# First modulation split into scale and shift in a hybrid GLA and convolution block on eight cores

## The chip, the cores and the metric

The kernel runs as one program on all 8 cores of one Trainium2 chip. Each of the four sequences is given to two cores: the first 17 subtiles of 128 positions go to an even core, the last 15 to an odd one. The metric is the device time in microseconds (us) of the slowest core. Engines: TensorE (PE) multiplies matrices into PSUM, of which the kernel uses eight banks; VectorE (DVE) and ScalarE (ACT) move and change data; GpSimd (POOL) issues the weight loads; SyncE (SP) issues other transfers.

## The reference

```
mod = silu(c) @ w_ada + b_ada              # (B, 6D)
shift1, scale1, gate1, shift2, scale2, gate2 = split(mod)
h = rmsnorm(x, norm1_w) * (1 + scale1) + shift1
q, k, v, g, lr, cb, cc, cx, ga, gb = split(h @ w_in)
log_a = log_sigmoid(lr @ w_gate_up + b_gate) / 16
o = gla_chunked(q / sqrt(128), k, v, log_a)          # 4 heads
y_a = (rmsnorm(o, gla_norm_w) * silu(g)) @ w_proj_a
y_b = (cb * conv3(cc * cx)) @ w_proj_b
x = x + gate1 * ((sigmoid(ga) * y_a + sigmoid(gb) * y_b) @ w_out)
h2 = rmsnorm(x, norm2_w) * (1 + scale2) + shift2
x = x + gate2 * (relu(h2 @ w_mlp1)**2 @ w_mlp2)
return rmsnorm(x, final_norm_w)
```

D is 1024, there are 4 sequences of 4096 positions.

## The kernel before

Two programs stand in one file. Even cores (names that end in `_a`) take tiles of 4, 4, 3, 3 and 3 subtiles. Odd cores (`_b`) first run a short pass over the other half's positions (only lr, k and a product with the activations) to get the state that enters their half, then tiles of 4, 4, 4 and 3. The writer records operations with what they read and write; `schedule` then places them, by costs that it assumes for each operation, on five in-order engine queues; a wait holds all that stands behind it in its queue. `AV` is an operation that the planner may give to ACT or to DVE.

What matters here is the start of an even core. POOL issues the loads of the first tile's four subtiles (`xb_a`) and of `wlrs_a`, then, in the order of `plan()`, four chunks of `w_ada` (1024 KB each in SBUF, cast to bf16 on the way; the loads' slots are `wsl_a`, their semaphores `w0` to `w3`), then the k and q weights as float32 (`w32k_a`, `w32q_a`, 2048 KB each). Later it issues the second tile's `xb_a` and, when slots 2 and 3 come free, the two v weights. Chunks 0 and 1 of `w_ada` give shift1, 2 and 3 scale1. `ada(ci)` multiplies one chunk by silu(c), 32 products of one column, and DVE adds the bias into `modT`. When all four are there, `mod_finish` makes `a1T` = (1 + scale1) * norm1_w. The normalized activations (`xnb_a`, made on DVE in `xscale`) have been transposed into four PSUM banks by then (`hold`); ACT and DVE move them out as h = x * a1T + shift into `hT_a`.

From `hT_a` come, in this order: the low-rank products (`lr_piece`, 8 products with `wlr`, 512 columns each), which are split into three bf16 parts on DVE; the gates (`gate_pieces`: one product with `wg` per head, exp and ln on ACT into `Bt_a`, a scan on DVE); k for four heads (`k_piece`), q for four heads (`q_piece`), each multiplied by an exponential of the gates on the way out, k also transposed (`ktr`). The first subtile's k and q are also computed in float32 from `h32T_a` (`special_front`: 8 float32 transposes of `xn_a`, 8 moves on DVE): 128 columns of each head are float32 products with `w32k_a` and `w32q_a`, the other 384 are bf16 products with weights that were cast on ACT and DVE (`cast`). Then v, and the next tile's transposes (`tr_piece`) and gates lie woven between the chunked attention of the tile before (`gla_pieces`).

Of the kernel before, what the change touches and what calls it, by code (L numbers as in the profile page):

```python
# [7 lines left out]
BF16 = mybir.dt.bfloat16  # L8
# [278 lines left out]
def build_nc():  # L287
# [22 lines left out]
    with ExitStack() as es:  # L310
# [22 lines left out]
        rso = sb("rso", [128, 16], F32)  # L333
        ks = sb("ks", [128, 4], F32)
# [12 lines left out]
        def record(P, place, first):  # L347
# [24 lines left out]
            h32T = B("h32T", [8, 128], F32, oA + 8 * KB)  # L372
            junk = B("junk", [1024], BF16, oA + 12 * KB)
# [117 lines left out]

            made = [0]
# [23 lines left out]
            def rec_load(j, after=()):  # L516
                name, i = plan_[j]
                if first and name in ("k", "q"):
                    return
                n = 3072 if name == "c" else 4096  # L520
                src, dst = W[name][i], wsl[j % NW].t[:, 0:n]
                P.op("pool", lambda e: e.dma_start(out=dst, in_=src), list(after), [("w", j % NW)], dma=f"w{j % NW}", cost=6.1 * n / 4096)  # L522
# [10 lines left out]
            def use(name, i):  # L533
                j = wi[0]
                wi[0] += 1
                assert plan_[j] == (name, i), (plan_[j], name, i)
# [27 lines left out]
            for j in range(4):  # L564
                rec_load(j)
            if first:
                for dst, name, sem in ((w32k, "k", "c6"), (w32q, "q", "c5")):
                    P.op("pool", lambda e, dst=dst, name=name: e.dma_start(
                        out=dst.t[:, :, :].rearrange("p k c -> p (k c)"), in_=W[name][0]), [], dst.k(), dma=sem, cost=6.1)
# [86 lines left out]
            def tr_piece(T, kc):  # L656
                xn, h_ = xn_of(T), hbuf(T)

                def f():
                    _, pk, pb = bank()  # L660
                    TR([(pb[:, s * 128:(s + 1) * 128], xn.t[:, s, kc * 128:(kc + 1) * 128]) for s in range(T.n)], xnk(T), pk)
                    rd = pk + ["a1T", ("modT", 0), ("modT", 4)]
                    AV(h_.t[:, kc, :], pb[:, 0:T.w], rd, h_.k((kc * T.w, T.w)), scale=a1T[:, kc:kc + 1], bias=modT[:, kc:kc + 1])
                return (0.25, f)

            def lr_piece(T):

# [81 lines left out]
            def kprev(T, h):  # L749
                h_, w = hbuf(T), T.w  # L750

                def f():
                    p_, pk, _ = bank()
                    MM([(p_[:, 0:w], wk_[:, kc, h * 128:(h + 1) * 128], h_.t[:, kc, :], kc == 0, kc == 7) for kc in range(8)],
                       wkk + h_.k(), pk)
                    e2, e2k = e2p[h]
                    i = T.i * 4 + h
                    Vstt(kdT[0].t[:, h, 0:w], p_[:, 0:w], 1.0, e2, ALU.mult, ALU.mult, pk + e2k,
                         kdT[0].k((h * 512, w)) + [("ksp", T.i)], accum_out=ksp[:, i:i + 1])
                return (1.73, f)  # L760
# [39 lines left out]
            def special_front():  # L800
                for half in range(2):
                    p_, pk, _ = bank()
                    TR([(p_[:, j * 128:(j + 1) * 128], xn32.t[:, (half * 4 + j) * 128:(half * 4 + j + 1) * 128]) for j in range(4)],
                       xn32.k() + identf.k(), pk, idn=identf.t)
# [9 lines left out]
            T0 = seq[0]  # L814
# [22 lines left out]
            for ci in range(4):  # L837
                ada(ci)
# [5 lines left out]
            mod_finish(1)  # L844
            h0 = hbuf(T0)
            for kc in range(8):
                pb, pk = hold[kc // 2]
                o = pb[:, kc % 2 * 512:kc % 2 * 512 + T0.w]
                rd = pk + ["a1T", ("modT", 0), ("modT", 4)]
                wr = h0.k((kc * T0.w, T0.w))  # L850
                if kc // 2 % 2:
                    Vts(h0.t[:, kc, :], o, a1T[:, kc:kc + 1], modT[:, kc:kc + 1], ALU.mult, ALU.add, rd, wr)
                else:
                    A(h0.t[:, kc, :], o, AF.Identity, rd, wr, scale=a1T[:, kc:kc + 1], bias=modT[:, kc:kc + 1])
            run([lr_piece(T0)])
            run(gate_pieces(T0))
            wk_, wkk = use("k", 0)
            wkk = [wkk]
            if first:
                wkk = cast("k")  # L860
                special_front()
            else:
                Vcopy(sh_bf[:, :], modT[:, 0:8], [("modT", 0), ("modT", 4)], ["shbf"])
                weights(T0)
                run(sum([[a, b] for a, b in zip(sq_pieces(seq[1]), xs_pieces(seq[1]))], []))
                xload(seq[2])
            for T in past:
# [53 lines left out]
            def k_piece(T, h):  # L921
                par, w, h_ = T.i % 2, T.w, hT[T.i]
                fine = first and T.i == 0
                w0 = 128 if fine else 0

                def f():
                    e2, e2k = tmp()
                    A(e2[:, 0:w], Bt.t[:, h, 0:w], AF.Exp, Bt.k((h * 512, w)), e2k, scale=1.0 / 16.0)
                    p_, pk, _ = bank()
                    hs = slice(h * 128, (h + 1) * 128)  # L930
                    MM([(p_[:, w0:w], wk_[:, kc, hs], h_.t[:, kc, w0:w], kc == 0, kc == 7) for kc in range(8)], wkk + h_.k(), pk)
                    if fine:
                        MM([(p_[:, 0:128], w32k.t[:, kc, hs], h32T.t[:, kc, :], kc == 0, kc == 7) for kc in range(8)],
                           w32k.k() + h32T.k(), pk)
                    Vtt(kdT[par].t[:, h, 0:w], p_[:, 0:w], e2[:, 0:w], ALU.mult, pk + e2k, kdT[par].k((h * 512, w)))
                    if fine:
                        Vtt(kd32.t[:, h, :], p_[:, 0:128], e2[:, 0:128], ALU.mult, pk + e2k, kd32.k((h * 128, 128)))
# [61 lines left out]
            def gla_pieces(T):  # L999
# [94 lines left out]
                def phaseT(s):  # L1094
                    g = T.s0 + s

                    def f():
# [5 lines left out]
                        Vcopy(og.t[:, :, s * 128:(s + 1) * 128], pb[:, :].rearrange("p (k c) -> p k c", k=8), pk,  # L1103
                              [x for kc in range(8) for x in og.k((kc * T.w + s * 128, 128))])
# [465 lines left out]
```

How the kernel before makes its waits and increments, by code:

```python
                def go(P):  # L1474
                    for (waits, fn, sem, amt) in P.streams[eng_name]:
                        for (s_, v_) in waits:
                            e.wait_ge(S[s_], v_)
                        if fn is not None:
                            fn(e).then_inc(S[sem], amt)
```

## Time and profile before

| | before |
|---|---|
| median of 3 runs | 1281.63 us (1280.64 to 1282.39) |
| profiled execution | 1279.36 us, span of its slowest core (core 6) 1277.7 us |
| spans of the even cores | 1275.8 to 1277.7 us |
| spans of the odd cores | 1247.5 to 1250.3 us |
| PE busy, all of the span | 1219.8 us (95%) |
| DVE, ACT, POOL busy | 739.7 us (58%), 403.1 us (32%), 97.0 us (8%) |

The span runs from the first to the last instruction of a core; the device time of the same execution is 1.7 us longer. Times in the rows below are microseconds from the span's start, of core 6. A group of equal instructions that follow each other is one row of a timeline, and a float32 product leaves two records.

### The profile page before, as it was taken

The page shows a single profiled execution, that of the slowest core. Times are in us where ns is not written, and L with a number is a line of the kernel's source. Part 1 is how long each engine was busy: PE and PEld are TensorE (multiplying, and loading weights), DVE is VectorE, ACT ScalarE, POOL GpSimd, SP SyncE. Part 2 cuts the span into 40 slices and gives each one's busy share as a digit, 9 for nine tenths or more (in the row PEclk, how much of TensorE's full clock was granted, in tenths as well). Part 3 has the DMA queues.
Part 4 walks back from the last instruction along what each step waited for, and adds up shares of the span by engine and source line. Part 5 has one row for each costly group of instructions (what it writes and reads, how often), then busy time and mean ns, then how long its engine had stood idle before and what let it go on. Part 6 is the DMA issues. An engine that isn't in the chain of part 4 may idle for free.

```text
span 1277.7 us, 19969 instructions; the slowest of 8 cores (1247.5 to 1277.7 us)
## 1 busy us (share of the span) xinstructions
PE 1219.8 (95%) x7036; PEld 651.3 (51%) x7036; DVE 739.7 (58%) x1230; ACT 403.1 (32%) x943; POOL 97.0 (8%) x150
## 2 busy tenths in 40 slices
PE   1599999999999999999999999999999999999996
PEld 1365665555555555555555545555445545544552
DVE  2547876776666543333333476766656656656885
ACT  2457776421111332111111255421121121122442
POOL 3003433400000000000000000000000000000000
PEclk8699999999999999999999999999999999999998
DMA  8930100533535411111122900032220330033222
GB/s 192 271 104 2 51 2 33 117 59 68 107 59 99 92 34 34 34 33 34 33 40 50 322 3 1 5 79 41 35 58 1 66 66 2 1 66 67 100 99 85
DMA packets 16025, 84.41 MB, mean 66 GB/s; under 512 B 2112, under 2 KB 2208, under 8 KB 10288
## 3 DMA queue, kind: packets, MB, share of 16 engines
q0 software_dynamic: 8784, 58.76, 23.1%
q1 hardware_dynamic: 6992, 24.03, 5.0%
q8 instruction: 60, 0.98, 0.3%
q14 instruction: 45, 0.37, 0.1%
q10 hardware_dynamic: 144, 0.26, 0.1%
HBM read 124.40 MB, written 8.91 MB: 104 GB/s over the span
## 4 chain that ended last, share of the span: by engine, by line
PE 92%; DMA 3%; DVE 2%; issue 1%; POOL 1%; ACT 1%; POOLq 0%; DVEq 0%; ACTq 0%
PE psf L478 90%; DMA wsl_a<-w_ada 2%; PE psf L488 2%; DMA wsl_a<-w_conv 1%; DVE S_a L445 0%; DVE Bt_a L471 0%; DVE tmp_a L430 0%; DVE scb_a L430 0%; POOL xb_a L556 0%; DVE x_a L430 0%; POOL wsl_a L522 0%; DVE hT_a L433 0%; ACT on_a L423 0%; POOL S_bf_a L439 0%; DVE wsl_a L460 0%
## 5 line engine op out<-in xcount | busy, mean ns | idle before, releaser
L478 PE MATMUL psf<-hT_a,wsl_a 128*128 128x384 bf16 (+1 forms) x3520 | 671.5, 347 | 1.1 <-DVE scb_a L430 0.5
L478 PEld LDWEIGHTS psf<-hT_a,wsl_a 128*128 128x128 bf16 x3520 | 343.3, 98 | 299.7 <-issue 5.3
L423 ACT ACTIVATE tmp_a<-psf 128x512 f32<-128x512 f32 (+1 forms) x280 | 149.0, 533 | 547.7 <-PE psf L478 536.1
L478 PE MATMUL psf<-wsl_a,aT_a 128*128 128x512 bf16 (+1 forms) x1096 | 240.0, 380 | 2.3 <-DVE aT_a L430 2.3
L478 PEld LDWEIGHTS psf<-wsl_a,aT_a 128*128 128x128 bf16 x1096 | 107.3, 98 | 130.1 <-issue 5.0
L430 DVE TENSOR_TENSOR aT_a<-tmp_a 128x384 bf16<-128x384 f32 (+1 forms) x160 | 97.0, 611 | 110.8 <-ACT tmp_a L423 106.4
L430 DVE TENSOR_TENSOR tmp_a<-tmp_a,psf 128x384 f32<-128x384 f32 (+1 forms) x80 | 48.6, 607 | 158.0 <-ACT tmp_a L423 158.0
L430 DVE TENSOR_TENSOR x_a<-x_a,tmp_a 128x512 f32<-128x512 f32 x171 | 117.8, 689 | 18.4 <-DVE tmp_a L430 3.7
L430 DVE TENSOR_TENSOR tmp_a<-psf,g2b_a 128x512 f32<-128x512 f32 (+1 forms) x137 | 94.0, 686 | 36.7 <-PE psf L478 36.2
L439 POOL TENSOR_SCALAR S_bf_a<-S_a,dec 128x256 bf16<-128x256 f32 x64 | 59.1, 941 | 140.7 <-DVE S_a L445 140.7
L478 PE MATMUL psf<-cbuT_a,wsl_a 128*128 128x384 bf16 (+1 forms) x320 | 65.4, 347 | 0.0
L478 PE MATMUL psf<-ogT_a,wsl_a 128*128 128x384 bf16 (+1 forms) x320 | 65.4, 347 | 0.0
L478 PE MATMUL psf<-wsl_a,hT_a 128*128 128x512 bf16 x272 | 63.6, 379 | 0.0
L445 DVE SCALAR_TENSOR_TENSOR tmp_a<-ub_a,cst,tmp_a 128x384 f32<-128x384 f32 (+1 forms) x80 | 53.5, 671 | 14.1 <-ACT tmp_a L464 6.5
L478 PE MATMUL psf<-wsl_a,zT_a 128*128 128x512 bf16 x272 | 59.5, 379 | 0.1
L464 ACT ACTIVATE tmp_a<-psf 128x384 f32<-128x384 f32 (+3 forms) x43 | 22.9, 532 | 86.3 <-PE psf L478 86.3
L445 DVE SCALAR_TENSOR_TENSOR ogT_a<-ogT_a,cst,tmp_a 128x384 bf16<-128x384 bf16 (+1 forms) x40 | 26.8, 672 | 32.2 <-ACT tmp_a L423 32.2
L478 PEld LDWEIGHTS psf<-ogT_a,wsl_a 128*128 128x128 bf16 x320 | 31.2, 98 | 27.6
L478 PEld LDWEIGHTS psf<-cbuT_a,wsl_a 128*128 128x128 bf16 x320 | 31.2, 98 | 27.6
L522 POOL DMA_DIRECT2D wsl_a<-w x16 | 8.4, 528 | 483.5 <-PE psf L478 483.5
L430 DVE TENSOR_TENSOR ub_a<-tmp_a,psf 128x384 f32<-128x384 f32 (+1 forms) x40 | 24.3, 608 | 35.9 <-PE psf L478 35.6
L478 PEld LDWEIGHTS psf<-wsl_a,zT_a 128*128 128x128 bf16 x272 | 26.4, 98 | 31.5 <-issue 0.3
(139 smaller groups left out, 840.3 us busy)
## 6 DMA issues: line engine op xcount, KB each, us to landing
wsl_a<-w POOLq DMA_DIRECT2D x16, 1024.0 KB, 9.5
wsl_a<-w_ada POOLq DMA_DIRECT2D x12, 1024.0 KB, 11.1
x_a<-x_cur SPq DMA_DIRECT2D x17, 512.0 KB, 6.2
wsl_a<-w_merge POOLq DMA_DIRECT2D x8, 1024.0 KB, 8.2
out<-x_a SPq DMA_DIRECT2D x16, 512.0 KB, 2.6
wsl_a<-w_conv POOLq DMA_DIRECT2D x8, 768.0 KB, 7.1
xb_a<-x_cur SPq DMA_DIRECT2D x9, 512.0 KB, 4.5
xb_a<-x_cur POOLq DMA_DIRECT2D x8, 512.0 KB, 19.8
```

What stands on the lines that cost most here:

```text
L423: P.op("act", lambda e: e.activation(out=out, in_=in_, func=func, **kw), r, w, cost=0.19 + 0.00083 * size(in_) + (0.2 if "accum_out" in kw ...
L430: V(lambda e: e.tensor_tensor(out=out, in0=a, in1=b, op=op), out, r, w)
L439: P.op("pool", lambda e: e.tensor_scalar_mul(out=out, in0=a, scalar1=s), r, w, cost=0.27 + 0.0026 * size(out))
L445: V(lambda e: e.scalar_tensor_tensor(out=out, in0=a, scalar=s, in1=b, op0=op0, op1=op1, **kw), out, r, w)
L464: P.op(("act", "dve"), (lambda e: e.activation(out=out, in_=in_, func=func, **kw), av), r, w, cost=(0.19 + 0.00083 * size(in_), 0.13 + 0.0 ...
L478: ins = e.matmul(out=o, lhsT=l, rhs=rh, start=st, stop=sp_)
L488: ins = e.transpose(out=o, in_=i, identity=idn[:, :])
L522: P.op("pool", lambda e: e.dma_start(out=dst, in_=src), list(after), [("w", j % NW)], dma=f"w{j % NW}", cost=6.1 * n / 4096)
```

## The change

Scale and shift are taken apart in the first tile that a core computes. The loads come in the order scale chunks (2, 3), k weight, shift chunks (0, 1), q weight. When scale1 is there, the held transposes leave PSUM multiplied by `a1T` alone, into `hTs_a`. From these, lr and k of the first tile are multiplied at once (`lr0`, `k0`) and stay in five PSUM banks. When shift1 has come, its products with `wlr` and with the k weight are made (40 products of one column, `sh_bf`), copied to `shb` (the old `ce`), and added where lr and k leave PSUM. Since q, v and later stages need h itself, the even cores transpose the first tile once more and move it out with scale and shift (`tr_piece`). The float32 transposes now wait for the shift. On odd cores the pass over the other half uses scaled activations throughout and adds the shift on the way out.

Beside it: `xscale` and the move of the transposed attention output into `ogT` become `AV`; the assumed cost of a weight load goes from 6.1 to 5.8, that of a float32 load to 5.2; `use` finds its slot by name.

```diff
 def plan():
-    p = [("ada", i) for i in range(4)] + [("k", 0), ("q", 0), ("v", 0), ("v", 1)]
+    p = [("ada", i) for i in (2, 3, 0, 1)] + [("k", 0), ("q", 0), ("v", 0), ("v", 1)]
...
-            for j in range(4):
-                rec_load(j)
...
+            rec_load(0)
+            rec_load(1)
             if first:
...
+                load32(w32k, "k", "c6")
             else:
                 rec_load(4)
+            rec_load(2)
+            rec_load(3)
+            if first:
+                load32(w32q, "q", "c5")
...
-                Vsmul(xn.t[:, s, :], xb.t[:, s, :], rstd[:, s:s + 1], xk + [("rstd", s)], xn.k((s * 1024, 1024)))
+                AV(xn.t[:, s, :], xb.t[:, s, :], xk + [("rstd", s)], xn.k((s * 1024, 1024)), scale=rstd[:, s:s + 1])
...
-                    AV(R, p_[:, 0:w], pk, lk)
-                    Vtt(r_[64:128, 0:w], p_[64:128, 0:w], R[64:128, :], ALU.subtract, pk + lk, rk)
+                    if got or T.prev:
+                        AV(R, p_[:, 0:w], pk + ["ce"], lk, scale=1.0, bias=shb[:, 4:5])
+                        Vstt(r_[64:128, 0:w], p_[64:128, 0:w], shb[64:128, 4:5], R[64:128, :], ALU.add, ALU.subtract,
+                             pk + lk + ["ce"], rk)
...
+            lr0 = lr_mm(hs, T0.w)
+            wk_, wkk = use("k", 0)
...
+            k0 = [k_mm(hs, h, 128 if first else 0, T0.w) for h in range(4)]
+            ada(0)
+            ada(1)
...
+            Vcopy(sh_bf[:, :], modT[:, 0:8], SH, ["shbf"])
+            p_, pk, _ = bank()
+            MM([(p_[:, 4:5], wlr[:, kc, :], sh_bf[:, kc:kc + 1], kc == 0, kc == 7) for kc in range(8)]
+               + [(p_[:, h:h + 1], wk_[:, kc, h * 128:(h + 1) * 128], sh_bf[:, kc:kc + 1], kc == 0, kc == 7)
+                  for h in range(4) for kc in range(8)], ["wlr", "shbf"] + wkk, pk)
+            Vcopy(shb[:, 0:5], p_[:, 0:5], pk, ["ce"])
+            run([lr_piece(T0, lr0)])
             run(gate_pieces(T0))
...
             if first:
                 special_front()
+                run([tr_piece(T0, kc) for kc in range(8)])
...
+                    p_, pk = k0[h]
                     hs = slice(h * 128, (h + 1) * 128)
+                    MM([(p_[:, 0:128], w32k.t[:, kc, hs], h32T.t[:, kc, :], kc == 0, kc == 7) for kc in range(8)],
+                       w32k.k() + h32T.k() + pk, pk)
+                    Vtt(kd32.t[:, h, :], p_[:, 0:128], e2[:, 0:128], ALU.mult, pk + e2k, kd32.k((h * 128, 128)))
+                    Vtt(kd.t[:, h, 0:128], p_[:, 0:128], e2[:, 0:128], ALU.mult, pk + e2k, kd.k((h * 512, 128)))
+                    Vstt(kd.t[:, h, 128:w], p_[:, 128:w], shb[:, h:h + 1], e2[:, 128:w], ALU.add, ALU.mult,
+                         pk + e2k + ["ce"], kd.k((h * 512 + 128, w - 128)))
...
-                        Vcopy(og.t[:, :, s * 128:(s + 1) * 128], pb[:, :].rearrange("p (k c) -> p k c", k=8), pk,
-                              [x for kc in range(8) for x in og.k((kc * T.w + s * 128, 128))])
+                        AV(og.t[:, :, s * 128:(s + 1) * 128], pb[:, :].rearrange("p (k c) -> p k c", k=8), pk,
+                           [x for kc in range(8) for x in og.k((kc * T.w + s * 128, 128))])
```

How the even core's queues read at the places that matter. PE of before, from the fourth `w_ada` chunk (slot `w3`, scale) to the float32 k products:

```order
L478 MATMUL psf<-cact_bf,wsl_a 128x1 [waits E_dve,w3]
L478 MATMUL psf<-cact_bf,wsl_a 128x1 x31
L478 MATMUL psf<-hT_a,wlr 128x512 [waits E_dve,E_act]
L478 MATMUL psf<-hT_a,wlr 128x512 x7
L478 MATMUL psf<-tmp_a,wg 128x512 [waits E_dve,g0,g1,g2,g3,g4,g5]
L478 MATMUL psf<-tmp_a,wg 128x512 x3
L478 MATMUL psf<-hT_a,wsl_a 128x384 [waits E_dve,E_act]
L478 MATMUL psf<-hT_a,wsl_a 128x384 x15
L478 MATMUL psf<-h32T_a,w32k_a 128x128 x16
```

PE of the changed kernel, from the second scale chunk (slot `w1`) to the shift's products (slots `w2`, `w3` are the two shift chunks, `hTs_a` the scaled activations):

```order
L481 MATMUL psf<-cact_bf,wsl_a 128x1 [waits w1]
L481 MATMUL psf<-hTs_a,wlr 128x512 [waits E_dve,E_act]
L481 MATMUL psf<-cact_bf,wsl_a 128x1 [waits w2]
L481 MATMUL psf<-hTs_a,wsl_a 128x384 [waits E_dve,E_act]
L481 MATMUL psf<-hTs_a,wsl_a 128x384 x31
L481 MATMUL psf<-cact_bf,wsl_a 128x1 [waits w3]
L481 MATMUL psf<-cact_bf,wsl_a 128x1 x31
L491 MATMUL psf<-identf_a,xn_a 128x128 [waits E_dve]
L491 MATMUL psf<-identf_a,xn_a 128x128 x3
L481 MATMUL psf<-sh_bf,wlr 128x1 [waits E_dve]
L481 MATMUL psf<-sh_bf,wlr 128x1 x7
L481 MATMUL psf<-sh_bf,wsl_a 128x1 x32
```

The 32 k products moved from behind the gates to ahead of the last shift chunk's products, and they stand behind those of the first shift chunk; the float32 transposes moved behind the last chunk. ACT of the changed kernel in the next stretch, from the copy of lr to the first tile's exponentials of the gates (`junk_a` is the square of the next tile's `xb_a`):

```order
L467 ACTIVATE tmp_a<-psf,ce 128x512 [waits E_dve]
L467 ACTIVATE hT_a<-psf,modT,a1T 128x512 [waits E_pe] x4
L467 ACTIVATE wsl_a<-w32q_a 128x512 [waits c5]
L426 ACTIVATE junk_a,ss<-xb_a 128x1024 [waits p0]
L426 ACTIVATE Bt_a<-psf,nbg 128x512 [waits E_pe]
L426 ACTIVATE Bt_a<-Bt_a 128x512 [waits E_act]
L426 ACTIVATE Bt_a<-psf,nbg 128x512 [waits E_pe] x2
L426 ACTIVATE Bt_a<-Bt_a 128x512 [waits E_act] x2
L426 ACTIVATE Bt_a<-psf,nbg 128x512 [waits E_pe]
L467 ACTIVATE hT_a<-psf,modT,a1T 128x512 [waits E_pe]
```

Before, the eight exponentials and logarithms stood right behind one cast of the q weight, and the eight moves into `hT_a` far ahead of them; now seven of those moves and a square stand among them or ahead.

## Rows read from the trace of the kernel before

**Rows 1.** Cores: spans and granted TensorE clock.

```profile
core 6: 1277.7 us, clock 0.982
core 7: 1250.3 us, clock 0.981
```

**Rows 2.** Stretches of core 6: us, busy of PE, PEld, DVE, ACT, POOL (instructions), PEclk, DMA.

```profile
0.00:50.50 50.50, 11.71 (x177) 8.62 (x178) 19.10 (x52) 11.42 (x24) 13.79 (x34) 0.74 0.92 232
50.50:79.40 28.90, 28.90 (x216) 22.91 (x217) 16.32 (x30) 19.66 (x43) 0.00 (x0) 0.93 0.67 167
79.40:250.00 170.60, 164.43 (x1148) 98.19 (x1147) 119.78 (x235) 115.28 (x334) 61.34 (x69) 0.99 0.18 48
```

**Rows 3.** Waits of PE: engine line <- releaser: us in total, times, longest.

```profile
PE psf L478 <- DMA wsl_a<-w_ada: 12.7, 3, 6.9
...
PE psf L478 <- DVE qdT_a L445: 1.4, 1, 1.4
```

**Rows 4.** Chain of waits at the start: start us, us, what.

```profile
7.49 29.73 DMA wsl_a<-w_ada
```

**Rows 5.** Loads issued by line 568, and their time to landing.

```profile
L568 POOL DMA_DIRECT2D w32k_a<-w_k x1: 600/600/600, 8.0 to 8.0; - x1
...
DMA to landing us min/median/max: 35.7/38.3/40.9
```

**Rows 6.** Timeline of PE: start us, us, engine, line, what [idle before].

```profile
17.50 1.94 PE L488 MATMUL psf<-identf_a,xn_a 128*128 128x128 f32 x8 [17.50 <-DVE xn_a L436]
...
31.71 0.99 PE L478 MATMUL psf<-cact_bf,wsl_a 128*128 128x1 bf16 x32 [6.92 <-DMA wsl_a<-w_ada]
37.35 0.99 PE L478 MATMUL psf<-cact_bf,wsl_a 128*128 128x1 bf16 x32 [4.65 <-DMA wsl_a<-w_ada]
42.19 3.57 PE L478 MATMUL psf<-hT_a,wlr 128*128 128x512 bf16 x8 [3.84 <-DVE h32T_a L433]
50.49 1.87 PE L478 MATMUL psf<-tmp_a,wg 128*128 128x512 bf16 x4 [4.73 <-DVE wsl_a L460]
52.15 4.01 PE L478 MATMUL psf<-hT_a,wsl_a 128*128 128x384 bf16 x16
...
59.57 2.76 PE L478 MATMUL psf<-hT_a,wsl_a 128*128 128x384 bf16 x16
62.17 3.73 PE L478 MATMUL psf<-h32T_a,w32k_a 128*128 128x128 f32 x32
...
79.42 0.39 PE L488 MATMUL psf<-ident,xnb_a 128*128 128x128 bf16 x4
```

**Rows 7.** Timeline of DVE, the first tile.

```profile
38.45 0.16 DVE L430 TENSOR_TENSOR modT<-psf,cst 128x4 f32<-128x4 f32 x1 [5.49 <-PE psf L478]
...
41.09 2.64 DVE L433 TENSOR_SCALAR h32T_a<-psf,a1T,modT 128x128 f32<-128x128 f32 x8
...
48.10 0.42 DVE L468 CAST tmp_a<-tmp_a 64x512 bf16<-64x512 f32 x1
...
49.02 0.69 DVE L430 TENSOR_TENSOR tmp_a<-tmp_a 32x512 bf16<-32x512 f32 x1
```

**Rows 8.** Timeline of ACT, the first tile.

```profile
52.33 1.15 ACT L423 ACTIVATE Bt_a<-Bt_a 128x512 f32<-128x512 f32 x2
...
60.52 1.04 ACT L423 ACTIVATE junk_a<-xb_a 128x1024 bf16<-128x1024 f32 x1
```

**Rows 9.** Timeline of PE before the last tile's attention.

```profile
213.46 0.38 PE L478 MATMUL psf<-v_a,ke_a 128*128 128x256 bf16 x2 [1.41 <-DVE qdT_a L445]
...
215.10 2.72 PE L478 MATMUL psf<-hT_a,wsl_a 128*128 128x384 bf16 x8 [0.41 <-DVE S_a L445]
```

**Rows 10.** Short stretches, columns as in Rows 2.

```profile
23.00:24.00 1.00, 0.19 (x8) 0.22 (x9) 0.00 (x0) 0.00 (x0) 0.00 (x0) 0.98 0.90 157
54.50:55.00 0.50, 0.50 (x4) 0.23 (x3) 0.50 (x1) 0.50 (x2) 0.00 (x0) 0.82 1.14 197
215.00:216.00 1.00, 0.90 (x3) 0.43 (x4) 1.00 (x3) 0.97 (x3) 1.00 (x2) 0.55 0.06 16
```

More of the change, by code:

```diff
@@ L333, in build_nc @@
         rso = sb("rso", [128, 16], F32)
+        shb = ce
+        xh = lno[:, 0:8].bitcast(BF16).rearrange("p (k j) -> p k j", j=2)
         ks = sb("ks", [128, 4], F32)
@@ L490, in TR @@
                 P.op("pe", fn, list(r) + ["ident"], w, cost=0.05 + 0.056 * len(trs))
+            T0 = seq[0]
+            SH = [("modT", 0), ("modT", 4)]
             made = [0]
@@ L521, in rec_load @@
                 src, dst = W[name][i], wsl[j % NW].t[:, 0:n]
-                P.op("pool", lambda e: e.dma_start(out=dst, in_=src), list(after), [("w", j % NW)], dma=f"w{j % NW}", cost=6.1 * n / 4096)
+                P.op("pool", lambda e: e.dma_start(out=dst, in_=src), list(after), [("w", j % NW)], dma=f"w{j % NW}", cost=5.8 * n / 4096)
             def cast(name):
@@ L533, in use @@
             def use(name, i):
-                j = wi[0]
+                j = plan_.index((name, i))
                 wi[0] += 1
-                assert plan_[j] == (name, i), (plan_[j], name, i)
                 n = 3072 if name == "c" else 4096
@@ L812, in run @@
                     f()
-            T0 = seq[0]
             for s in range(T0.n):
@@ L836, in record @@
                 hold.append((pb, pk))
-            for ci in range(4):
-                ada(ci)
+            ada(2)
+            ada(3)
+            mod_finish(1)
+            hs = hTs if first else hTp[0]
+            for kc in range(8):
+                pb, pk = hold[kc // 2]
+                o = pb[:, kc % 2 * 512:kc % 2 * 512 + T0.w]
+                wr = hs.k((kc * T0.w, T0.w))
+                if kc // 2 % 2:
+                    Vsmul(hs.t[:, kc, :], o, a1T[:, kc:kc + 1], pk + ["a1T"], wr)
+                else:
+                    A(hs.t[:, kc, :], o, AF.Copy, pk + ["a1T"], wr, scale=a1T[:, kc:kc + 1])
+            if not first:
+                for kp, (pb, pk) in enumerate(hold):
+                    o, i_ = xh[:, 2 * kp:2 * kp + 2, :], pb[:, :].rearrange("p (j c) -> p j c", j=2)[:, :, 0:2]
+                    if kp % 2:
+                        Vcopy(o, i_, pk, [("lno", 0), ("lno", 1)])
+                    else:
+                        A(o, i_, AF.Copy, pk, [("lno", 0), ("lno", 1)])
+            lr0 = lr_mm(hs, T0.w)
+            wk_, wkk = use("k", 0)
+            wkk = [wkk]
+            if first:
+                wkk = cast("k")
+            k0 = [k_mm(hs, h, 128 if first else 0, T0.w) for h in range(4)]
+            ada(0)
+            ada(1)
             if first:
@@ L843, in record @@
                 xload(seq[1], after=[("w", 3)])
[L844 to L855, printed above, removed]
+            Vcopy(sh_bf[:, :], modT[:, 0:8], SH, ["shbf"])
+            p_, pk, _ = bank()
+            MM([(p_[:, 4:5], wlr[:, kc, :], sh_bf[:, kc:kc + 1], kc == 0, kc == 7) for kc in range(8)]
[3 more added lines that the diff above has]
+            run([lr_piece(T0, lr0)])
             run(gate_pieces(T0))
-            wk_, wkk = use("k", 0)
-            wkk = [wkk]
             if first:
-                wkk = cast("k")
                 special_front()
+                run([tr_piece(T0, kc) for kc in range(8)])
             else:
-                Vcopy(sh_bf[:, :], modT[:, 0:8], [("modT", 0), ("modT", 4)], ["shbf"])
+                for j in range(2):
+                    t_, tk = tmp()
+                    Vtt(t_[:, 0:8].unsqueeze(2), xh[:, :, 1 - j:2 - j], a1T[:, :].unsqueeze(2), ALU.mult, [("lno", 0), ("lno", 1), "a1T"], tk)
+                    Vtt(hTh[:, :, j:j + 1], t_[:, 0:8].unsqueeze(2), modT[:, 0:8].unsqueeze(2), ALU.add, tk + SH, ["hTh"])
                 weights(T0)
@@ L877, in record @@
                 gs = gate_pieces(nx)
-                ks_ = [kprev(T, h) for h in range(4)]
+                ks_ = [kprev(T, h, k0[h] if T is T0 else None) for h in range(4)]
                 norm = sq_pieces(nn) + (xs_pieces(nn) if nn.i == 0 or nn.prev else [])
@@ L883, in record @@
                     run(ks_)
-                    for j in range(2):
-                        Vcopy(hTh[:, :, j:j + 1], h0.t[:, :, 1 - j:2 - j], h0.k(), ["hTh"])
                 run(kt)
@@ L928, in f @@
                     A(e2[:, 0:w], Bt.t[:, h, 0:w], AF.Exp, Bt.k((h * 512, w)), e2k, scale=1.0 / 16.0)
-                    p_, pk, _ = bank()
-                    hs = slice(h * 128, (h + 1) * 128)
[L931 to L937, printed above, removed]
+                    kd = kdT[par]
+                    if not fine:
+                        p_, pk = k_mm(h_, h, 0, w)
+                        Vtt(kd.t[:, h, 0:w], p_[:, 0:w], e2[:, 0:w], ALU.mult, pk + e2k, kd.k((h * 512, w)))
+                        return
+                    p_, pk = k0[h]
+                    hs = slice(h * 128, (h + 1) * 128)
+                    MM([(p_[:, 0:128], w32k.t[:, kc, hs], h32T.t[:, kc, :], kc == 0, kc == 7) for kc in range(8)],
[4 more added lines that the diff above has]
+                         pk + e2k + ["ce"], kd.k((h * 512 + 128, w - 128)))
                 return (1.73, f)
```

44 lines of the change are left out of this document (28 added, 16 removed).

## The prediction, made before the changed kernel ran

> **What bounds the kernel now.** First the comparison of cores: an even core, core 6, sets the end, with a span of 1277.7 us; the odd core beside it is done after 1250.3 [rows 1]. So only the even program counts; what the change does to the odd one is free up to 27 us.
>
> Then the stretches of core 6 [rows 2]. The reader is to see three things. In the first 50.5 us PE is busy for 11.7: that stretch is not PE's. From 50.5 to 79.4 it is busy for all of 28.9 us. From there to 250 it idles 170.6 - 164.4 = 6.2 us. The waits of PE name the releaser at the start: 12.7 us for chunks of w_ada [rows 3], and the chain of waits runs through that load from 7.49 to 37.22 [rows 4]. What ends last in the start is therefore the fourth load of a queue that lands one weight after another: the third chunk's products start at 31.71, the fourth's at 37.35 [rows 6], the k weight lands at 8.0 + 35.7 = 43.7, the q weight at about 8.5 + 40.9 = 49.4 [rows 5]. Behind the fourth chunk come, one after the other, the moves into h, lr (42.19), PE idle for 4.73 while lr is split, and the gates at 50.49 [rows 6].
>
> **The change, step by step, for an even core.** I follow PE to one point: the end of the first tile's float32 q products, before the next tile's transposes at 79.42 [rows 6]. One group of such transposes (0.2) lies ahead of it, so the point is 79.2.
>
> *Loads.* They keep their places in POOL's queue and change names. The k weight takes third place (31.7, by the third chunk), the shift chunks the fourth and fifth: 37.3 and 43.7. The float32 weight is twice as large in SBUF, but it took 43.7 - 37.2 = 6.5 us against 37.35 - 31.71 = 5.6 for a chunk, so I count it as a chunk and keep up to 1 us for it. The last load that the gates need lands 6.4 us later than before. That is the price of the change. The v weights are issued later, behind 37.3 and 43.7, but the queue still holds q and the second x then, so they land as before.
>
> *lr and k go into the wait.* The scale is there when the second chunk is, ahead of 31.7; lr on the scaled activations is over before the k weight comes. Its 8 casts, 7 of them on ACT at about 0.55 (the two of a 512-wide row take 1.15 [rows 8]), end at 36. But PE's queue has the first shift chunk's products ahead of the k products, so these start at 37.3 + 1.0 = 38.4. There are 32 of 384 columns. At the low clock level (1.2 GHz) 8 lr products of 512 took 3.57, so one of 384 takes 0.33; at the high one (2.4 GHz) 16 take 2.60 from start to start, 0.163 each [rows 6]. The granted clock rose at 54.7 0.82 from 54.5 to 55.0 [rows 10], 4.2 us after dense work began at 50.49. Taking the same 4.2: 13 products low, 19 high, 4.2 + 3.1 = 7.3, end at 45.7. The last shift chunk has landed at 43.7 and waits for that: its products run to 46.7, where the fourth chunk's ended at 38.3 before. I am 8.4 us behind.
>
> *From the last chunk to the gates.* Before, 50.49 - 38.34 = 12.15. Now: modT (0.16 and two handovers [rows 7]) 47.1; four of the eight float32 transposes at 1.94 / 8 = 0.24 [rows 6] 48.1; 40 products of one column at 0.99 / 32 = 0.031, 1.25, to 49.3; the other four transposes to 50.3. Copying the sums to shb and lr out on ACT are over by then. DVE has four h32T moves of 2.64 / 8 = 0.33 behind the second transposes, to 51.7, and only then lr's split: 0.69 + 0.42 + 0.69 and a handover [rows 7], the gates at 54.0. That is 7.3 instead of 12.15. I am 3.5 behind.
>
> The Trainium skill, page "TensorE: Matmul & The Clock Gate", section "Wait — 56ns, not 53.3ns?", gives two floors for products of few columns: about 25 ns, and about 62 where the sequencer's firmware handles each one. The 31 ns of the row stand by the first; by the second the 40 products would take 2.5 us, and the sum would end 1.2 later.
>
> *From the gates on.* Before, 28.7 us of PE work to the point. Gone from it: 32 k products (3.85 + 2.60 = 6.45, start to start); a quarter of the float32 k products, which now runs ahead of the gates (16 products 3.73 [rows 6], so 1.85); 0.8 of the gates' 1.66, if the clock is high. New: four of the eight groups of transposes at 0.22, 0.9. Left: 20.5, so 74.5 without a stall: 4.7 early.
>
> *What is late next.* The gate chain on ACT: eight exponentials and logarithms of some 0.57 [rows 8] = 4.6, and among them the next tile's square (1.04 and its sum, 1.2 [rows 8]) and three moves into h of about 0.6, 1.9. From 54.3 that is 62.0. The q products need all of h, and PE reaches them at 54.0 + 0.9 + 5.6 + 0.9 = 61.4. DVE's scans and the k moves, three now for each head, lie beside that. I count 1.0 for this stall: 3.7 early with the clock high.
>
> *The clock behind the k products.* From 45.7 to 52 PE does one-column products, transposes and waits. In this trace the granted clock fell at 24.0 after transposes and one-column products (0.98 from 23 to 24 [rows 10]), and at 215.1 after PE had idled 1.41, a little later 0.41, with two pairs of small products between [rows 9, 10]. If it falls here too, the float32 head ahead of the gates takes 3.7 instead of 1.85 (no row has it low; the estimate is the ratio of the levels) and pushes the gates by 1.4, to 55.4: 2.3 early. I take the middle of 2.3 and 3.7, 3.0, since both patterns lie near.
>
> *The rest.* The second float32 and bf16 transposes are in the sum. Scaling x on ACT instead of DVE at 8 to 18 us ends before the second chunk matters. The attention output's copies go 11 of 17 to ACT; PE idles 6.2 us in that whole stretch, so this is worth between +6.2 and, on the other side, one more stall of the kind at 213 for a tile edge (below). I take nothing: the queues read almost alike there.
>
> Sum against the profiled execution: 1279.36 - 3.0 = 1276.4; it lies 2.3 below the median of the runs, 1281.63, so the forecast is 1278.6, and its own range, gains of 2.0 to 4.0, is 1277.6 to 1279.6. A change under 0.2% (2.6 us) I call none: the measurement can hardly tell it.
>
> **The rivals.**
>
> *The wait moves and takes the gain with it.* The k products sit in front of the last shift chunk's. If the clock rises late, at 6 us rather than 4.2 after they start, five more of them run low, and the last chunk's products are pushed by 5 x (0.33 - 0.163) = 0.8 more; with the low clock behind it the gain is 2.3 - 0.8 = 1.5: 1280.1. For it: lr ran 3.57 us low without a rise [rows 6]. Against it: the k products are as dense as what raised the clock at 54.7.
>
> *More than the start is won.* Before the last tile's attention PE idled 1.41 and 0.41 us, and the clock fell: 8 products of 384 took 2.72 instead of 1.38 (half of 2.76) [rows 6, 9]. That is 1.41 + 0.41 + 1.34 = 3.2 us at a place where DVE was full. If ACT takes the copies and DVE comes on time, the gain is 6.2: 1275.4. Against it: DVE's queue around that place is the same but for one copy.
>
> *Slower: ACT becomes the tile edges' bound.* The gates of the four later tiles go through ACT, which is busy 115.3 of 170.6 us [rows 2] and gets 11 copies and 5 scalings of 1024 elements, near 1.04 each [rows 8], 17 us more. An edge at which the gates come late costs what the one at 213 cost, 3.2. One more such edge leaves 3.0 - 3.2 = -0.2, no change; from two on it is slower: 1278.6 + 6.4 = 1285.0. Against it: ACT keeps a third of that stretch, and the planner gave it the work where it counted it free.
>
> **How the numbers follow.** Forecast 0.42, of which 0.34 lies beyond the 2.6 us and 0.08 within; the moved wait 0.28; more than the start 0.15; tile edges 0.15. So faster 0.34 + 0.15 = 0.49, same 0.08 + 0.28 = 0.36, slower 0.15. The range reaches a little past the larger gain below, for the 1 us of the float32 load either way, and half into the slower case above: 1274.3 to 1283.6.
>
> **What would show it.** In the changed profile, PE's k products start near 38.4 and end near 45.7, not at 36 (queue order) and not at 49 (clock). The last shift chunk's products then start with no wait for a DMA. The gates start at 54 to 55.5. The point before the second tile's transposes, less one group of v products (1.7) that now lies ahead of it, is 75.5 to 77. PE's idle time between there and 250 stays near 6 us. Wrong would be: the fifth load landing later than 45, PE waiting for ACT by more than 2 us before the q products, or the clock low from 46 to 60; each takes the gain away. An odd core at 1270 or more would void the first step.

## The result, and the profile after

| | before | changed |
|---|---|---|
| median of 4 runs each, side by side | 1281.14 us | 1274.55 us (1272.53 to 1275.03) |
| ratio, 95% interval | | 0.9946 (0.9932 to 0.996) |
| profiled execution | 1279.36 us | 1274.64 us |

The change wins 6.6 us, 0.54%. The forecast had 3.0 (1278.6); the direction was right, the size was not. In some executions, of most kernels here, one die runs for a long stretch at a granted clock of 0.81; the ratios leave these out, and where such an execution was profiled (both copies on DVE, below) falls are counted on the other die alone.

Cores of the changed kernel, spans and granted clock, as in [rows 1]:

```profile
core 0: 1269.0 us, clock 0.992
...
core 2: 1273.1 us, clock 0.990
...
core 4: 1270.2 us, clock 0.992
...
core 6: 1269.1 us, clock 0.990
```

Core 2 sets the end, 3 to 4 us behind the other three, which now lie together near 1269.5. Two things set it apart in this trace: a fall of the clock near 208 (below), and 6.5 us from 1047 on at a granted clock of 0.81, by estimate 1.2 us of its time, which the other three do not show. Before, all four lay between 1275.8 and 1277.7.

The start on core 2, timeline of PE (columns as in [rows 6]):

```profile
27.81 3.33 PE L481 MATMUL psf<-hTs_a,wlr 128*128 128x512 bf16 x8 [3.90 <-ACT hTs_a L426]
35.60 0.99 PE L481 MATMUL psf<-cact_bf,wsl_a 128*128 128x1 bf16 x32 [4.47 <-DMA wsl_a<-w_ada]
36.45 7.58 PE L481 MATMUL psf<-hTs_a,wsl_a 128*128 128x384 bf16 x32
43.87 0.94 PE L481 MATMUL psf<-cact_bf,wsl_a 128*128 128x1 bf16 x32
...
49.76 3.73 PE L481 MATMUL psf<-h32T_a,w32k_a 128*128 128x128 f32 x16
53.28 1.70 PE L481 MATMUL psf<-tmp_a,wg 128*128 128x512 bf16 x4
...
61.93 2.76 PE L481 MATMUL psf<-hT_a,wsl_a 128*128 128x384 bf16 x16 [0.59 <-ACT hT_a L467]
...
77.05 1.06 PE L491 MATMUL psf<-ident,xnb_a 128*128 128x128 bf16 x16
```

lr and k stand in the wait for the loads, the last shift chunk's products follow k without a wait, and the stall before q is 0.59. On this core the start came out as the forecast has it.

Three stretches, columns as in [rows 2]: core 6 of the changed kernel from 77.2 to 250; then the stretch from the first `v_a`,`ke_a` product to the last transposes of `on_a`, on core 6 of before and on core 4 of the changed kernel, where the same 1237 matmuls are recorded:

```profile
77.20:250.00 172.80, 166.51 (x1147) 99.88 (x1165) 122.07 (x241) 122.70 (x340) 61.23 (x69) 1.00 0.18 47
```

```profile
100.00:286.81 186.81, 180.64 (x1237) 107.61 (x1236) 136.91 (x264) 112.64 (x345) 62.65 (x73) 0.99 0.19 45
```

```profile
96.30:279.60 183.30, 178.30 (x1237) 107.03 (x1236) 132.63 (x260) 120.81 (x349) 62.54 (x73) 1.00 0.20 46
```

PE's idle time from 77.2 to 250 is 172.8 - 166.5 = 6.3 us, as before (6.2, [rows 2]). Yet the same 1237 products take 3.5 us less: 1.2 of it is idle time (6.2 to 5.0), and 2.3 is *busy* time. A wait of PE for DVE, here on core 6 of before, is gone in the changed kernel:

```profile
180.48 0.33 PE L488 MATMUL psf<-ident,xnb_a 128*128 128x128 bf16 x3 [1.06 <-DVE qdT_a L445]
```

For most of the busy time the granted clock says why: 0.99 before, 1.00 after. One fall of the clock is worth some 1.6 us; the other 0.7 is not explained. Here are the three waits of [rows 9] again, in the changed kernel, first on core 6, then on core 2:

```profile
206.07 0.38 PE L481 MATMUL psf<-v_a,ke_a 128*128 128x256 bf16 x2 [1.41 <-DVE qdT_a L448]
206.93 0.38 PE L481 MATMUL psf<-v_a,ke_a 128*128 128x256 bf16 x2 [0.47 <-DVE S_a L448]
207.71 1.46 PE L481 MATMUL psf<-hT_a,wsl_a 128*128 128x384 bf16 x8 [0.41 <-DVE S_a L448]
```

```profile
207.37 0.38 PE L481 MATMUL psf<-v_a,ke_a 128*128 128x256 bf16 x2 [1.41 <-DVE qdT_a L448]
208.22 0.59 PE L481 MATMUL psf<-v_a,ke_a 128*128 128x256 bf16 x2 [0.47 <-DVE S_a L448]
209.00 2.72 PE L481 MATMUL psf<-hT_a,wsl_a 128*128 128x384 bf16 x8 [0.20 <-DVE S_a L448]
```

The instructions, their order and the first two waits are the same. On core 2 the clock falls to 1.2 GHz, as it did before on all four even cores, and 8 products take 2.72 us; on cores 0, 4 and 6 it does not, and they take 1.46. Such a drop behind a wait is called a fall from here on. The second such place is at the end, core 6 of before and of the changed kernel:

```profile
1249.94 2.76 PE L478 MATMUL psf<-hT_a,wsl_a 128*128 128x384 bf16 x16
1254.99 12.23 PE L478 MATMUL psf<-wsl_a,aT_a 128*128 128x512 bf16 x56 [2.29 <-DVE aT_a L430]
```

```profile
1242.92 2.76 PE L481 MATMUL psf<-hT_a,wsl_a 128*128 128x384 bf16 x16
1247.19 10.54 PE L481 MATMUL psf<-wsl_a,aT_a 128*128 128x512 bf16 x55 [1.51 <-DVE aT_a L433]
```

56 products in 12.23 us against 55 in 10.54: before, the clock fell behind the wait (0.58 in the row below, of core 6 of before), on all four even cores; after, on none.

```profile
1256.00:1257.00 1.00, 1.00 (x5) 0.39 (x3) 0.04 (x1) 0.00 (x0) 0.00 (x0) 0.58 0.12 41
```

The whole account, from milestones in PE's timelines, as means over the four even cores of the two profiled executions:

| from, to | before | changed | won |
|---|---|---|---|
| start to the first `v_a`,`ke_a` product | 98.89 | 95.76 | 3.1 |
| to the last transposes of `on_a` | 186.82 | 183.72 | 3.1 |
| to the first product with `ogT_a`, then with `zT_a` | 439.33 | 439.33 | 0.0 |
| to PE's last product | 541.08 | 540.19 | 0.9 |
| tail behind PE's last product | 10.45 | 11.32 | -0.9 |
| span | 1276.57 | 1270.33 | 6.2 |

In the middle, one fall of 1.6 us is gone on three cores of four (1.2), and so is the wait of 1.06 for DVE near 179; the rest of the 3.1, about 0.8, is not assigned. At the end a fall of 1.7 is gone on all four and the wait is 0.8 shorter; new waits for weights (0.5 to 1.6 at 829), core 2's stretch at 0.81 (0.3 in the mean) and the longer tail give it back. So the end, with its fall, adds nothing to what the change won: the gain is the start and the middle, half each.

### The profile page after: what moved, and what is told of

It is laid out like the page before. It is cut to its first block, busy times and chain, and to the rows that moved or that the text cites. A ratio compares the mean times of both kernels' runs of the same rounds, so it can differ in the third digit from the quotient of the medians.

```text
span 1273.1 us, 20138 instructions; the slowest of 8 cores (1241.9 to 1273.1 us)
## 1 busy us (share of the span) xinstructions
PE 1224.9 (96%) x7108; PEld 657.3 (52%) x7108; DVE 733.3 (58%) x1226; ACT 421.3 (33%) x961; POOL 96.6 (8%) x150
## 4 chain that ended last, share of the span: by engine, by line
PE 92%; DMA 4%; DVE 1%; issue 1%; ACT 1%; POOL 1%; POOLq 0%; DVEq 0%; ACTq 0%
PE psf L481 90%; DMA wsl_a<-w_ada 2%; PE psf L491 2%; DMA wsl_a<-w_conv 1%; DMA wsl_a<-w 1%; ACT Bt_a L426 0%; DVE Bt_a L474 0%; ACT tmp_a L426 0%; DVE h32T_a L436 0%; DVE S_a L448 0%; POOL xb_a L560 0%; DVE tmp_a L433 0%; POOL wsl_a L527 0%; POOL S_bf_a L442 0%; ACT on_a L426 0%
```

## The experiments

Theories at the outset: the extra 3.5 us come from the copies that ACT took over (COPIES), from another order of the queues (ORDER), or, once the rows above were read, from the clock (CLOCK). Ratios are to the kernel before on the same chip, whose median there was 1279.5 to 1279.7. Even cores with a fall of the clock in the profiled execution, counted in stretches of 1 us:

| kernel | fall near 208 to 215 | wait before the last products, falls | ratio (95%) |
|---|---|---|---|
| before | 4 of 4 | 2.29 us, 4 of 4 | |
| changed, again | 2 of 4 (1 of 4 the first time) | 1.51, none | 0.9949 (0.9935 to 0.9962) |
| both copies on DVE | elsewhere (176) | 2.29, none of 2 | 0.998 (0.997 to 0.9991) |
| `ogT_a` on DVE | none | 1.51, none | 0.9944 (0.9931 to 0.9957) |
| `xscale` on DVE | 4 of 4 | 2.29, 4 of 4 | 0.9976 (0.9966 to 0.9986) |
| before, both copies free | 2 of 4 | 2.42, 2 of 4 | 1.001 (1.0001 to 1.0019) |
| before, load costs alone | none | 2.91, none | 0.9985 (0.9975 to 0.9995) |
| k ahead of the shift | none | 2.91, 2 of 4 | 0.9981 (0.9972 to 0.999) |
| before, waits filled | none | 0.83, none | 0.9976 (0.9966 to 0.9986) |
| changed, waits filled | none | 0.54, none | 0.9944 (0.9931 to 0.9957) |
| `xscale` on DVE, filled | none | 0.83, none | 0.996 (0.9946 to 0.9973) |
| changed, start filled | 2 of 4 | 1.51, none | 0.9936 (0.9921 to 0.995) |
| changed, all filled | none | 0.54, none | 0.9933 (0.9919 to 0.9946) |

**Which edit carries it.** The two `AV` edits were taken back together, then each alone, and put alone into the kernel before. The changed load costs stayed in every variant of the changed kernel.

```diff
-                AV(xn.t[:, s, :], xb.t[:, s, :], xk + [("rstd", s)], xn.k((s * 1024, 1024)), scale=rstd[:, s:s + 1])
+                Vsmul(xn.t[:, s, :], xb.t[:, s, :], rstd[:, s:s + 1], xk + [("rstd", s)], xn.k((s * 1024, 1024)))
...
-                        AV(og.t[:, :, s * 128:(s + 1) * 128], pb[:, :].rearrange("p (k c) -> p k c", k=8), pk,
+                        Vcopy(og.t[:, :, s * 128:(s + 1) * 128], pb[:, :].rearrange("p (k c) -> p k c", k=8), pk,
```

Both back (the first expectation), `ogT_a` alone, `xscale` alone:

> Scale and shift taken apart as in the changed kernel, but xscale and the move into ogT_a are back on DVE alone. The start was won as forecast (about 3.1 us on the even cores); another 3.5 us came between 85 and 290 us. Theory COPIES (the 3.5 us come from the ogT_a moves that ACT took over): gain 3.1 against before, 1278.0 us, and the gain that core 0 has at its first ke_a product stays the same to its last on_a transpose. Theory ORDER (the 3.5 us come from the split itself: earlier gates and another order of the queues): gain 6.6, 1274.5 us. In between, 1276, both have a part.

> The changed kernel with only the move into ogT_a back on DVE (17 of 17 there); xscale may still go to ACT. COPIES: 3.5 us slower than the changed kernel, 1278.0 us. ORDER: as the changed kernel, 1274.5 us within 1. If it is xscale on ACT that brings the 3.5 us, 1274.5 too, and then the split alone stays at 1278.

> The changed kernel with only xscale back on DVE; the move into ogT_a stays free, 12 of 17 on ACT. With both on DVE the gain fell to 2.5 us and with the ogT_a move alone on DVE it stayed at 6.6. If it is xscale on ACT that lets the split's gain through: as with both on DVE, 2.5 us, 1277 us. If either of the two is enough to relieve DVE: 6.6, 1273 us. In its profile the waits on DVE near 175 (1.06) and before the last products (2.29) are there in the first case, and gone or shorter in the second.

With both on DVE 2.6 us are won, with `xscale` alone on DVE 3.1, with `ogT_a` alone on DVE all of it. COPIES in the form I gave it, by the `ogT_a` moves, is out. With `xscale` on DVE the start is as early as in the changed kernel (first `v_a`,`ke_a` product at 95.2, mean of the even cores, against 95.8) and the falls are back. Its core 4, at waits that read as in the changed kernel, and at the end (where the row stops with the view, after 33 of 55 products):

```profile
207.98 0.38 PE L481 MATMUL psf<-v_a,ke_a 128*128 128x256 bf16 x2 [1.41 <-DVE qdT_a L448]
208.83 0.38 PE L481 MATMUL psf<-v_a,ke_a 128*128 128x256 bf16 x2 [0.47 <-DVE S_a L448]
209.62 2.40 PE L481 MATMUL psf<-hT_a,wsl_a 128*128 128x384 bf16 x8 [0.41 <-DVE S_a L448]
...
1251.11 9.14 PE L481 MATMUL psf<-wsl_a,aT_a 128*128 128x512 bf16 x33 [2.29 <-DVE aT_a L433]
```

In the kernel before, the same two edits do nothing:

> The kernel before with only xscale and the move into ogT_a free for ACT; 13 of 17 moves go there. The start is as before: the gates near 50.5, the second tile's transposes near 79.4. COPIES: 3.5 us faster than before, 1277.6 us, won between 85 and 290 us. ORDER: no change, 1281.1 us.

It is 0.1% slower. Its cores tell more than its time: 0 and 6 had neither fall and took 1274.3 and 1275.5 us, 2 and 4 had both and took 1278.1 and 1279.2. The slowest core counts, so two cores without falls gain nothing.

The assumed costs of the loads alone, which change only the planner's order:

```diff
-                ... dma=f"w{j % NW}", cost=6.1 * n / 4096)
+                ... dma=f"w{j % NW}", cost=5.8 * n / 4096)
...
-                        ... dst.k(), dma=sem, cost=6.1)
+                        ... dst.k(), dma=sem, cost=5.2)
```

> The kernel before with only the assumed costs of the loads changed (5.8 for a chunk, 5.2 for a float32 weight), which changes no instruction, only the planner's order: a tenth of PE's rows and a fifth of DVE's stand elsewhere. Theory ORDER (small changes of the planner's order alone move the time by microseconds through its waits): a change by 1 to 3 us either way. CLOCK: as before within 1 us as long as the waits near 213 and before the last products are there; faster by 1.6 for each that is gone.

1277.74 us, 1.9 faster, with no engine given other work. Core 0 of it at the first of the two places:

```profile
211.22 0.38 PE L478 MATMUL psf<-v_a,ke_a 128*128 128x256 bf16 x2 [1.61 <-DVE qdT_a L445]
211.68 0.33 PE L488 MATMUL psf<-ident,kdT_a 128*128 128x128 bf16 x3
211.96 2.76 PE L478 MATMUL psf<-hT_a,wsl_a 128*128 128x384 bf16 x16
```

One wait of 1.61 stands where three did (1.41, 0.47, 0.41), 16 products take 2.76, and the middle stretch is 183.7 us, as in the changed kernel (means), though the wait of 1.06 is still there (at 177.82 on this core). The start is 1.0 us shorter as well (first `v_a`,`ke_a` product at 97.87, mean): behind lr PE waits 3.69 for the gates where it waited 4.73. Behind the middle stretch it loses again: 0.6 up to PE's last product (541.7 where the table has 541.08) and 0.7 in the tail (11.15). The wait before the last products, 2.91, is longer than before and none of its cores fell behind it; CLOCK had expected a change of 1.6 only with a wait gone. ORDER has its 1 to 3 us. So the new costs may have a part in the changed kernel's gain, in the start too; the changed kernel with the old costs was not run.

**What the falls are worth.** Products that nobody reads were put into the two waits, with all queues in their order:

```diff
             engs, fns, reads, writes, dma, _ = self.ops[i]
+            if engs[c] == "pe":
...
+                if fills and pe in fills:
+                    self.fill(n, at, wide, fills[pe])
+                if fills and ("first", pe) in fills:
+                    fns = (self.twice(self.mms[i][0], fns[0], fills["first", pe]),)
+                pe += 1
...
             self.emit(engs[c], fns[c], reads, writes, dma)
...
-            P.emit_all(order)
+            P.emit_all(order, {('first', 225): 6, 963: 9} if first else None)
```

The numbers are places in PE's order and counts of products; `twice` repeats an operation's first product ahead of it, `fill` repeats the last wide product into a bank whose content is used up.

> The kernel before, with products that nobody reads put into two waits of the even cores' PE: 6 products of 512 columns ahead of the 8 v products that stand before the 1.41 us wait at 213, and 9 of 384 columns in the wait of 2.29 us before the last 56 products. All other queues keep their order. Theory CLOCK (of the 6.6 us that the changed kernel won, 3.3 are falls of the granted clock, 1.6 us each, behind these two waits, and not instructions): the clock stays at 2.4 GHz behind both, PE's last product of an even core ends 3.3 us earlier, 1276.5 us against 1279.5. Rival WORK (the falls only mark where time was lost to waits): filled waits last as long, no change, 1279.5 us.

1276.6 us, 3.0 faster than before; CLOCK had 1276.5. Core 2 of it (L202 and L221 are the added products; five of the six at L202 left a record, and the last row stops with the view), and its clock behind both places:

```profile
210.93 1.24 PE L202 MATMUL psf<-wsl_a,hT_a 128*128 128x512 bf16 x5
212.01 1.89 PE L526 MATMUL psf<-wsl_a,hT_a 128*128 128x512 bf16 x8
214.01 0.38 PE L526 MATMUL psf<-v_a,ke_a 128*128 128x256 bf16 x2
214.86 0.38 PE L526 MATMUL psf<-v_a,ke_a 128*128 128x256 bf16 x2 [0.47 <-DVE S_a L492]
215.64 1.46 PE L526 MATMUL psf<-hT_a,wsl_a 128*128 128x384 bf16 x8 [0.41 <-DVE S_a L492]
...
1252.01 1.63 PE L221 MATMUL psf<-hT_a,wsl_a 128*128 128x384 bf16 x9
1254.47 3.83 PE L526 MATMUL psf<-wsl_a,aT_a 128*128 128x512 bf16 x16 [0.83 <-DVE aT_a L477]
```

```profile
216.00:217.00 1.00, 1.00 (x9) 0.61 (x8) 1.00 (x3) 0.52 (x2) 1.00 (x2) 1.00 0.00 0
1255.00:1256.00 1.00, 1.00 (x7) 0.41 (x5) 0.51 (x1) 0.00 (x0) 0.00 (x0) 1.00 0.00 0
```

The filled stretch is as long as the wait was (3.53 us in both kernels, from the four small products ahead of it to its end), so no wait went away; but the 8 products behind it take 1.46 us instead of 2.72 [rows 9], and the clock stands at 1.00 behind both places. WORK, by which the falls only mark time lost to waits, is out. The same in the changed kernel and in the one with `xscale` on DVE, and the changed kernel beside them:

```diff
-            P.emit_all(order)
+            P.emit_all(order, {('first', 234): 6, 972: 6} if first else None)
```

> The changed kernel with the same two waits filled, 6 products each. In its profile one even core of four (core 2) still had the fall at 208 and was the slowest, 3 us behind the others. CLOCK: no even core falls there, the slowest of the four comes 1 to 3 us earlier, 1272.5 us. WORK: no change, 1274.5 us.

> The changed kernel with xscale on DVE alone (which won 3.0 us and had both falls of the clock back, 4 of 4 even cores at 210 and at 1251), now with its two waits filled: 6 products ahead of the v products before the wait at 208, 9 in the wait of 2.29 us before the last products. CLOCK (start and falls make up the gain, whatever engine xscale runs on): both falls go, 3.3 us faster than without the filling, 1273.3 us. WORK (xscale on ACT shortens queues, and that was the gain): no change, 1276.6 us.

> The changed kernel, unchanged, on the same chip as the next three, to have its time beside them: 1274 us, 6.6 under before, with a fall of the clock behind the wait near 207 on some of its even cores and none before the last products.

The changed kernel came to 1273.96 and, filled, to 1272.09, with even cores at 1269.1 to 1269.6 in the profile: no straggler. These are times of two chips; by the ratios the difference is 0.6 us, and their intervals overlap, so it is not shown by the time alone. With `xscale` on DVE (9 products at the end instead of 6) the filling brought the ratio from 0.9976 to 0.996, 2.1 us where CLOCK had 3.3. In the profile its even cores end 1.7 behind those of the filled changed kernel (means, 1271.03 and 1269.36), by the ratios 2.0; 1.6 of that lies in the middle stretch (185.07 against 183.48 us, means), where it waits 0.72 near 141 and 1.06 near 175 for DVE and the other does not. So with `xscale` on ACT the planner's order has a worth besides the falls.

**The start.** Two attempts at its clock and its queue order.

```diff
-                        for jj in range(4) for kc in range(8)], [wk, "cactbf"], pk + [("free", wk[1])])
+                        for jj in range(4) for kc in range(8)], [wk, "cactbf"] + list(extra), pk + [("free", wk[1])])
...
-            ada(0)
-            ada(1)
+            ada(0, k0[3][1] if first else ())
+            ada(1, k0[3][1] if first else ())
```

> The changed kernel with the products of both shift chunks ordered behind the 32 k products, so that k no longer stands behind the first shift chunk (which lands at 35.6). k products then start when the weight is cast, near 33.5 instead of 36.5, and end near 41, before the last shift chunk lands (42.4): its products start at 42.4 instead of 43.9 and everything behind comes 1.5 us earlier, 1273.0 us (START theory: queue order cost 1.5). Rival: the first shift chunk's 32 products (1 us) now stand behind k too, and what follows waits for DVE and ACT rather than PE: under 0.7 us, 1274 or no change.

It came to 1277.45, slower than the changed kernel. Core 0:

```profile
32.97 5.36 PE L481 MATMUL psf<-hTs_a,wsl_a 128*128 128x384 bf16 x32 [0.62 <-DVE wsl_a L463]
38.48 0.94 PE L481 MATMUL psf<-cact_bf,wsl_a 128*128 128x1 bf16 x32
43.57 0.99 PE L481 MATMUL psf<-cact_bf,wsl_a 128*128 128x1 bf16 x32 [4.15 <-DMA wsl_a<-w_ada]
...
52.68 1.48 PE L481 MATMUL psf<-tmp_a,wg 128*128 128x512 bf16 x3 [2.61 <-DVE hT_a L466]
```

k starts at 33.0 as expected and runs at 2.4 GHz throughout (5.36 us on cores 0, 2 and 6; 7.03 on core 4), but the last chunk lands no earlier; PE then waits 4.15 and the clock is low again from 43 to 57. The rival's other half came too: the planner put all float32 k products behind the gates, PE waits 2.61 ahead of the gates, and the first `v_a`,`ke_a` product (97.65, mean) is 1.9 later than in the changed kernel.

With 8, then 14 products behind lr (the latter with the two later waits filled as well):

```diff
-            P.emit_all(order)
+            P.emit_all(order, {7: 8} if first else None)
...
+            P.emit_all(order, {('first', 234): 6, 972: 6, 7: 14} if first else None)
```

> The changed kernel with 8 products of 512 columns that nobody reads behind lr, in the 4.5 us in which PE waits for the first shift chunk. It tries the clock term of the forecast's start (k products partly at 1.2 GHz: 36.45 to 44.0, the last shift chunk's products start 1.5 us after its landing at 42.4). CLOCK: the clock is at 2.4 GHz when k starts, the 32 products take 5.3 us instead of 7.5, the last shift chunk is met at its landing, the second tile's transposes come 1.5 us earlier, 1273 us. If the loads alone set the start: no change at the second tile's transposes.

> The changed kernel with the waits at 207 and before the last products filled (6 each), and 14 products behind lr in the wait for the first shift chunk, where 8 raised the clock but left 2.3 to 3.7 us idle, after which it had fallen again on three of four cores. CLOCK: the k products run at 2.4 GHz on all even cores, 5.3 us instead of 7.5, and the whole comes 1 to 2 us before the filling of the two later waits alone (1272.1): 1270.5 us. If 14 products run past the chunk's landing, or the clock falls again behind k: 1272, nothing beside the two later waits.

Core 2 with 8 products, core 6 with 14:

```profile
30.45 2.60 PE L221 MATMUL psf<-hTs_a,wlr 128*128 128x512 bf16 x8
35.84 0.99 PE L529 MATMUL psf<-cact_bf,wsl_a 128*128 128x1 bf16 x32 [2.79 <-DMA wsl_a<-w_ada]
36.69 8.02 PE L529 MATMUL psf<-hTs_a,wsl_a 128*128 128x384 bf16 x32
```

```profile
30.77 3.71 PE L221 MATMUL psf<-hTs_a,wlr 128*128 128x512 bf16 x14
36.04 0.94 PE L529 MATMUL psf<-cact_bf,wsl_a 128*128 128x1 bf16 x32 [1.56 <-DMA wsl_a<-w_ada]
36.84 5.36 PE L529 MATMUL psf<-hTs_a,wsl_a 128*128 128x384 bf16 x32
```

With 8, three of four cores lost the clock again in the 2.8 to 3.7 us left idle (core 0, with 2.3, kept it); the ratio can't be told from the changed kernel's. With 14 all four ran k in 5.36 us. At 1270.87 us that is the fastest version here, 0.67% under before (CLOCK had 1270.5), and each of its five runs (1269.97 to 1271.97) lies under each of the changed kernel's on the same chip (1272.35 to 1274.32); its first `v_a`,`ke_a` product is 1.2 earlier than with the two later waits filled alone (93.97 against 95.19, means).

## Why the prediction was right on the start and wrong on the size

- *Loads:* right, a little pessimistic. The first shift chunk's products start at 35.6 on core 2, not 37.3 (35.6 to 37.3 on the four).
- *lr and k go into the wait:* right. k stands behind the first shift chunk and starts at 36.45 (forecast 38.4); 7.58 us for the 32 products (7.3), and the last chunk waits for k, as said; its products start at 43.87 to 45.79 on the four cores.
- *From the last chunk to the gates:* 43.87 to 53.28 is 9.4 us; the forecast had 45.7 to 54.0, 8.3, and 9.7 with the low clock that core 2 had (the float32 head took 3.73). The gates lie at 52.9 to 53.8.
- *From the gates on, and what is late next:* right. The stall before q is 0.59 (1.0). The point before the second tile's transposes, 77.05 less one v group of 1.73, is 75.3 (forecast 75.5 to 77); on the four cores 74.0 to 75.5. Sum of the start: 3.0 forecast, 3.1 measured as the mean of four cores. Core by core it is 2.0 to 5.2 at the first `v_a`,`ke_a` product, and 5.2 on core 6, whose loads landed latest of the four in the profile of before and whose rows the forecast follows: that the mean came so close is in part luck.
- *The rest:* this is the step that failed: "I take nothing: the queues read almost alike there." From the first `v_a`,`ke_a` product to the last transposes of `on_a` the change won another 3.1 us (means of the four even cores): about 1.2 by the fall that is gone on three of them, about 1.1 by the wait for DVE near 179 that is gone, and 0.8 that stays open. PE's idle time from there to 250 did stay near 6 us on core 6, as I had written; what that sign could not see is the clock. Before, it fell behind two waits on every even core, 1.6 and 1.7 us, of which I had seen the first [rows 10] and read it as part of the wait. Filling the two waits in the kernel before is worth 3.0 us by itself.
- *The rival "more than the start is won"* had the place and, by luck, nearly the sum (6.2, at 0.15). Its mechanism was wrong: the waits of 1.41 and 0.41 did not go, DVE comes as late as before. What went is the 1.3 of low clock that I had added to them (on three cores of four) and the wait of 1.06. A second fall, at the end, stood in none of my rows; it went too, and waits for weights and a longer tail took its gain.
- *The slower rival*, ACT at the tile edges, did not come, though ACT took 11 of the copies. The odd cores ended at 1241.9 to 1243.6 us and play no part.

Not settled: what decides, at equal waits, on which core and in which run the clock falls. Three waits of 1.41, 0.47 and 0.41 were followed by a fall on 4 of 4 cores in two kernels, on none in another, on 1 or 2 of 4 in the rest, with the same instructions around them. That the falls are fewer in the changed kernel with `xscale` on ACT than with it on DVE (1 or 2 of 4 and none, against 4 of 4 at both places) was measured, its way was not. The kernel before with both copies free had half its falls gone too (2 of 4 at both places) and was no faster.

## What to carry to other kernels

Price a wait of PE not by its length alone but by the clock behind it: look at the granted clock in short stretches behind every wait of the size seen here (1.4 us and more, alone or with shorter ones behind it), on every core, since the slowest core counts and one fall on one core of four takes the gain of the others. Where the wait can't be removed, cheap products into a dead bank can hold the clock if they fill enough of it (8 in the start, which left 2.8 to 3.7 us idle, did not); two such places and one in the start took the changed kernel from 1273.96 to 1270.87 us. And where a planner sets the order, a change of two assumed costs moved the time by 1.9 us, so a gain of that size says little about the edit until the rows show where it lies.

## What the hardware did that I had not expected

- A fall to 1.2 GHz behind a wait cost PE, by the rows above, some 1.6 us of busy time, whether the wait was 2.3 us in one piece or 2.3 in three with small products between them. Behind 1.51 us none of 16 even cores fell (four profiles); behind 2.29 to 2.91, 12 of 22.
- The same waits and instructions give a fall on one core and none on its neighbour (209.00 and 207.71 above). The Trainium skill, page "TensorE: Matmul & The Clock Gate", section "What's actually happening", says that the window of the monitor which sets the clock runs freely and does not restart with the kernel. Falls that come on one core and not on the next are compatible with that, but no run here shows it.
